# Pass bounds of the experts kept in TensorE's registers

## The chip, the cores and the metric
One core of a Trainium2 chip runs the whole program. The metric is device time in microseconds from the start to the end of one execution. The kernel before took 1514.49 us as the median of three runs (1512.52 to 1516.03).

## The reference
One layer of a diffusion backbone, for 256 latent tokens of width 1024 with 256 context tokens. A mixer (gated linear attention and a long convolution, both gated) comes first, and then the mixture of experts, where the change lies:

```python
logits = (t @ w_router + b_router)
top_val, top_idx = lax.top_k(logits, TOP_K)          # 4 of 32
gates = softmax(top_val), scattered to (256, 32)
for e in range(N_EXPERTS):
    u = t @ w_up[e] + b_up[e]                        # 1024 -> 2048
    glu = jnp.minimum(u[:, 0::2], 7.0)
    lin = jnp.clip(u[:, 1::2], -7.0, 7.0)
    a = glu * sigmoid(1.702 * glu) * (lin + 1.0)
    out += gates[:, e:e+1] * (a @ w_down[e] + b_down[e])
```

All values are float32. An expert's weights are 8 MB (up) and 4 MB (down), so the 32 experts have 384 MB of them, nearly all that the kernel reads.

## The kernel before, in words
The mixer runs in the first 500 us or so. Then the tokens are routed, and each expert computes only the tokens that chose it. They are packed into passes of 32 tokens: an expert with 70 tokens has three passes. A pass has a number i that counts through all experts; `bounds[q]` to `bounds[q + 1]` are the numbers of the passes of the q-th expert in the order of work. `bounds` is a row of 33 integers in SBUF, written once by VectorE. All engines run loops over these numbers, so the count of passes is known only on the chip, and each engine loads the bounds into registers of its own.

TensorE's program for an expert is `expert(m, s)`: expert 3 m + s, with m a loop of the hardware and s unrolled 0, 1, 2. It loads the lower and upper bound (line 842), then runs a loop of `up` passes and a loop of `down` passes over the same numbers.

- `up` (line 796): bias by a small bfloat16 matmul (line 801, the first of an expert), eight chunks of weights with 4 column groups each (line 806), then it gathers the tokens of the next pass (lines 763 and 770) and turns this pass's activations (line 815).
- `down` (line 818): first it scatters the result of the pass before (line 777), then it waits for VectorE's copy of the activations and multiplies by four chunks u = 0 to 3 (line 829). A float32 matmul appears as two loads and two matmuls, so one u has 16 matmuls in the trace. After u = 1 it turns the spread matrix for the scatter (line 836); at its end it waits until ScalarE has evacuated that (line 838).

Weights come in chunks of 1 MB through a ring of 18 places, one and a half experts. SyncE issues them in order (`group`, line 355). A chunk may be fetched once the one that lay there was used in the last pass of its expert; for that TensorE counts up `up_used` after each chunk of `up`, and `down_used` after each u. So an expert with several passes frees its places only in the last pass, and one with a single pass frees all at once. The order of the experts mixes both.

SyncE, VectorE and ScalarE load the bounds for themselves in their own loops, and are not touched by the change.

Of the kernel before, what the change touches and what calls it, by code (L numbers as in the profile page):

```python
# [37 lines left out]
E = 32  # L38
SLOTS = 32
MAXI = 64  # L40
# [63 lines left out]
def build_program(nc, vecs, cons, xt, zt, hw, hw4, window, wmix, wr, wgk, wrouter, brouter,  # L104
                  wexp, bup, bdown, out):
    with ExitStack() as ctx:
        made = {}

        def sem(name):
            if name not in made:  # L110
                made[name] = ctx.enter_context(nc.semaphore(name))
            return made[name]
# [30 lines left out]
        def region(r, n=1):  # L143
            at = PLACE.index(r)
            assert PLACE[at:at + n] == list(range(r, r + n))
            return regions[:, at:at + n, :].rearrange("p r n -> p (r n)")
# [12 lines left out]
        def half(b, h):  # L159
            return bank[b][:, h * 256:h * 256 + 256]  # L160
# [72 lines left out]
        bounds = region(10)[0:1, 704:704 + E + 1].bitcast(I32)  # L233
# [147 lines left out]
        def _(pe):  # L381
# [391 lines left out]
            def scatter():  # L773

                for b in range(2):
                    for q in range(4):
                        last = mm(half(4 + q, b), ysb[32 * q:32 * q + 32, b * P:b * P + P],  # L777
                                  back[32 * q:32 * q + 32, :], start=False, stop=False,
                                  skip_group_check=True)
                last.then_inc(sem("scattered"), 1)  # L780
# [9 lines left out]
            def weights(c, m, s):  # L790

                loaded_sem, before = place_loaded(place(s, c))
                pe.wait_ge(loaded_sem, 32 * m + 16 * (before + turn_of(s, c)))
                return chunks[:, place(s, c) * 2048:place(s, c) * 2048 + 2048]

            def up(i, m, s):

                pe.wait_ge(sem("xe_ready"), i + 1)
                pe.wait_ge(sem("bsel_ready"), i + 1)
                for q in range(4):  # L800
                    mm(bank[0][32 * q:32 * q + 32, :], bsel, bp[:, q * 512:q * 512 + 512],  # L801
                       start=True, stop=False)
                for k in range(KT):
                    w = weights(k, m, s)
                    for q in range(4):
                        last = mm(bank[0][32 * q:32 * q + 32, :], xe[:, k % 2, k // 2, :],  # L806
                                  w[:, q * 512:q * 512 + 512], start=False, stop=(k == KT - 1))
                    last.then_inc(sem("up_used"), 1)
                pe.wait_ge(sem("pick_ready"), i + 2)
                rows()  # L810
                pe.wait_ge(sem("xrow_ready"), i + 2)
                turn_rows()
                pe.wait_ge(sem("a_ready"), i + 1)
                for b in range(2):
                    last = pe.transpose(bank[1][:, b * P:b * P + P], am[:, b * P:b * P + P], ident)  # L815
                last.then_inc(sem("turned"), 1)

            def down(i, m, s):

                pe.wait_ge(sem("y_ready"), i + 1)
                pe.wait_ge(sem("back_ready"), i + 1)
                scatter()
                pe.wait_ge(sem("aT_ready"), i + 1)
                for u in range(4):
                    w = weights(8 + u, m, s)
                    for a in range(2):
                        for q in range(4):
                            last = mm(bank[2][32 * q:32 * q + 32, 0:256], aT[:, a, u, :],  # L829
                                      w[:, a * D + q * 256:a * D + q * 256 + 256],  # L830
                                      start=(u == a == 0), stop=(u == 3 and a == 1))
                    last.then_inc(sem("down_used"), 1)
                    if u == 1:
                        pe.wait_ge(sem("spread_ready"), i + 1)
                        for t in range(TT):
                            last = pe.transpose(bank[1][:, 256 + t * P:][:, 0:P], spread[:, t, :], ident)  # L836
                        last.then_inc(sem("spread_turned"), 1)
                pe.wait_ge(sem("back_ready"), i + 2)

            def expert(m, s):  # L840

                first, end = (pe.value_load(bounds[0:1, bass.ds(3 * m + (s + n), 1)], min_val=n,
                                            max_val=MAXI - 1) for n in range(2))
                with pe.Fori(first, end) as i:
                    up(i, m, s)
                with pe.Fori(first, end) as i:
                    down(i, m, s)

            for part in ((0, 6), (6, E // 3)):
                with pe.Fori(*part) as m:  # L850
                    for s in range(3):
                        expert(m, s)
                if part[0] == 0:

                    pe.wait_ge(sem("bdn_loaded"), 16)
                    for c in range(KT):
                        last = mm(half(4 + c // 2, c % 2), bdn[:, c // 2, c % 2 * P:c % 2 * P + P], gateT,
                                  start=False, stop=False, skip_group_check=True)
                    last.then_inc(sem("bdn_added"), 1)
                    pe.wait_ge(sem("bdn_added"), 1)  # L860
            for s in range(E % 3):
                expert(E // 3, s)
            n = pe.value_load(nitems, min_val=E, max_val=MAXI - 1)
# [825 lines left out]
```

## Time and profile before
| what | value |
|---|---|
| median of three runs | 1514.49 us |
| the profiled execution, time | 1515.68 us |
| its span, first to last instruction | 1513.9 us |
| TensorE busy | 1311.5 us, 87% |
| bytes that DMA moved | 482.48 MB |
| chain that ended last | TensorE 59%, DMA 18%, SyncE's queue 9%, VectorE 7%, issue 4% |
| first matmul of the first expert | 529.5 us |

The span is one execution as the profiler saw it. TensorE's busy share says little here, since matmuls are pipelined and the two halves of the span have different limits.
### The profile page before, as it was taken

Reading aid. Unit: us, or ns where it says so; the run is one execution under the profiler, and the core shown is the slowest. Engines: PE = TensorE matmul, PEld = TensorE weight load, DVE = VectorE, ACT = ScalarE, POOL = GpSimd, SP = SyncE. Lnnn points to the kernel's source line nnn. Section 1 sums busy time; section 2 is a strip of 40 time slices with the busy share of each in tenths; the row PEclk is TensorE's granted clock in tenths of the full one; section 3 lists DMA queues with packets and bytes.
Section 4 is the critical chain, followed back from the end, with each engine's and each line's share of the span. In section 5 each row is a group of like instructions: output and inputs, shape, how many; then the busy total and the mean of one; then the engine's idle time right before and its main releaser. Section 6 shows DMA issues by size and latency. Waiting matters only on the chain.

```text
span 1513.9 us, 29608 instructions
## 1 busy us (share of the span) xinstructions
PE 1311.5 (87%) x11392; PEld 714.8 (47%) x11393; DVE 353.4 (23%) x934; ACT 285.3 (19%) x515; POOL 24.7 (2%) x17
## 2 busy tenths in 40 slices
PE   7999999999999699999999987978888878776665
PEld 3788787888888434343334332322323223222112
DVE  5400335711311412221221211211112112111102
ACT  3001932111200212222121211211111111111101
POOL 1000000000030000000000000000000000000000
PEclk9999999999999799999999999989999899898877
DMA  9722345444357467969999999999999999999994
GB/s 357 293 86 81 137 162 205 176 163 149 125 187 282 163 270 291 404 263 373 400 414 398 422 422 422 421 421 422 422 421 421 422 421 422 422 422 422 422 421 199
DMA packets 68791, 482.48 MB, mean 319 GB/s; under 512 B 7660, under 2 KB 9037, under 8 KB 10734
## 3 DMA queue, kind: packets, MB, share of 16 engines
q1 hardware_dynamic: 68236, 480.30, 78.1%
q10 hardware_dynamic: 386, 1.32, 0.3%
q8 instruction: 33, 0.54, 0.1%
q0 software_dynamic: 128, 0.26, 0.0%
q14 instruction: 8, 0.07, 0.0%
HBM read 480.80 MB, written 1.05 MB: 318 GB/s over the span
## 4 chain that ended last, share of the span: by engine, by line
PE 59%; DMA 18%; SPq 9%; DVE 7%; issue 4%; ACT 3%; DVEq 0%; ACTq 0%
DMA mem<-in_wexp 18%; PE bank L806 16%; PE bank L408 15%; PE bank L829 9%; SPq L322 8%; PE bank L418 5%; PE bank L777 3%; PE bank L426 1%; PE bank L815 1%; DVE mem L1514 1%; DVE mem L1518 1%; PE bank L801 1%; PE bank L659 1%; DVE mem L1509 1%; PE bank L836 1%
## 5 line engine op out<-in xcount | busy, mean ns | idle before, releaser
L806 PE MATMUL bank<-mem 128*32 128x512 f32 x3264 | 422.9, 654 | 81.5 <-DMA mem<-in_wexp 81.5
L408 PE MATMUL bank<-mem 128*128 128x256 f32 x1280 | 280.9, 380 | 1.7 <-DVE mem L1196 1.7
L806 PEld LDWEIGHTS bank<-mem 128*32 128x32 f32 x3264 | 102.0, 114 | 359.0 <-DMA mem<-in_wexp 197.3
L408 PEld LDWEIGHTS bank<-mem 128*128 128x128 f32 x1280 | 242.1, 190 | 38.2 <-issue 6.1
L829 PE MATMUL bank<-mem 128*32 128x256 f32 x3264 | 199.8, 383 | 10.6 <-DMA mem<-in_wexp 10.3
L1508 DVE TENSOR_SCALAR mem<-bank 128x256 f32<-128x256 f32 x51 | 21.7, 425 | 509.9 <-PE bank L806 509.9
L829 PEld LDWEIGHTS bank<-mem 128*32 128x32 f32 x3264 | 96.0, 110 | 92.1 <-issue 26.2
L1075 ACT ACTIVATE mem<-mem 128x256 f32<-128x256 f32 x51 | 21.2, 416 | 455.3 <-DVE mem L1508 455.3
L1075 ACT ACT_TABLE_LOAD x51 | 65.4, 1283 | 44.4 <-issue 44.0
L777 PE MATMUL bank<-mem 32*128 32x256 f32 x832 | 60.5, 404 | 12.7 <-ACT mem L1084 10.1
L418 PE MATMUL bank<-mem 128*128 128x256 f32 x320 | 69.7, 379 | 0.0
L418 PEld LDWEIGHTS bank<-mem 128*128 128x128 f32 x320 | 60.7, 190 | 9.1 <-issue 0.8
L1488 DVE TENSOR_SCALAR mem<-mem 128x128 f32<-128x128 f32 x104 | 31.3, 344 | 143.2 <-PE bank L836 143.2
L763 PE MATMUL bank<-mem,kcx 128*32 128x256 f32 x832 | 60.1, 408 | 1.1 <-DVE kcx L1481 1.1
L1082 ACT ACTIVATE mem<-bank 128x256 f32<-128x256 f32 x51 | 19.6, 384 | 181.7 <-PE bank L836 181.7
L777 PEld LDWEIGHTS bank<-mem 32*128 32x128 f32 x832 | 39.6, 186 | 30.0 <-ACT mem L1084 20.1
L763 PEld LDWEIGHTS bank<-mem,kcx 128*32 128x32 f32 x832 | 29.7, 118 | 45.0 <-issue 37.5
L801 PE MATMUL bank<-mem 96*32 96x512 bf16 x204 | 20.9, 396 | 31.9 <-issue 29.1
L770 PE MATMUL bank<-mem,kcx 128*128 128x128 f32 x104 | 23.1, 304 | 26.1 <-ACT kcx L1060 26.1
L1084 ACT ACTIVATE mem<-bank 128x256 f32<-128x256 f32 x51 | 19.6, 384 | 90.2 <-PE bank L829 90.2
L770 PEld LDWEIGHTS bank<-mem,kcx 128*128 128x128 f32 x104 | 10.6, 142 | 53.5 <-ACT kcx L1060 53.5
L1481 DVE TENSOR_SCALAR kcx<-mem 128x32 f32<-128x32 f32 x104 | 20.1, 238 | 59.7 <-issue 56.1
(272 smaller groups left out, 836.4 us busy)
## 6 DMA issues: line engine op xcount, KB each, us to landing
mem<-in_wexp SPq DMA_DIRECT2D x384, 1024.0 KB, 25.8
mem<-in_wmix SPq DMA_DIRECT2D x68, 1024.0 KB, 6.1
mem<-in_xt SPq DMA_DIRECT2D x4, 512.0 KB, 7.0
mem<-in_window SPq DMA_DIRECT2D x1, 1024.0 KB, 11.8
out_t<-mem SPq DMA_DIRECT2D x8, 128.0 KB, 1.8
mem<-in_cons SPq DMA_DIRECT2D x1, 866.0 KB, 4.8
mem<-in_bup ACTq DMA_DIRECT2D x3, 256.0 KB, 7.2
mem<-in_hw SPq DMA_DIRECT2D x1, 512.0 KB, 9.9
```

Of the source, the lines that this page charges most:

```text
L322: sp.dma_start(chunks[:, where * 2048:where * 2048 + 2048], src).then_inc(place_loaded(where)[0], 16)
L408: last = mm(half(j, m), w[:, k, m * P:m * P + P], rhs[:, k, :], start=(k == 0), stop=(k == KT - 1))
L418: last = mm(half(b, t), lhs[:, k, t * P:t * P + P], w[:, k, :], start=(k == 0), stop=(k == KT - 1))
L763: last = mm(bank[3][32 * q:32 * q + 32, 0:256], pick[:, t, :], tok[:, t, q * 256:q * 256 + 256], start=(t == 0), stop=(t == TT - 1))
L770: last = pe.transpose(bank[3][:, 256 + b * P:][:, 0:P], xrow[:, b * P:b * P + P], ident)
L777: last = mm(half(4 + q, b), ysb[32 * q:32 * q + 32, b * P:b * P + P], back[32 * q:32 * q + 32, :], start=False, stop=False, skip_group_che ...
L801: mm(bank[0][32 * q:32 * q + 32, :], bsel, bp[:, q * 512:q * 512 + 512], start=True, stop=False)
L806: last = mm(bank[0][32 * q:32 * q + 32, :], xe[:, k % 2, k // 2, :], w[:, q * 512:q * 512 + 512], start=False, stop=(k == KT - 1))
L829: last = mm(bank[2][32 * q:32 * q + 32, 0:256], aT[:, a, u, :], w[:, a * D + q * 256:a * D + q * 256 + 256], start=(u == a == 0), stop=(u ...
L1075: act_fn(sg, glu, ACT.Sigmoid, scale=ALPHA).then_inc(sem("sg_ready"), 1)
L1488: ins = ve.tensor_scalar(spread[:, t, :], slots, posI[:, t, bass.ds(i, 1)], gateI[:, t, bass.ds(i, 1)], ALU.is_equal, ALU.mult)
L1508: ve.tensor_scalar(glu, half(0, 0), LIMIT, None, ALU.min).then_inc(sem("glu_ready"), 1)
```

## The change
TensorE gets five registers, `edge[0]` to `edge[4]`, for the bounds 3 m to 3 m + 4. An expert takes its two bounds from them by a copy (`snap`). The bound that the next expert needs is loaded inside the down passes of this one, after the matmuls of u = 0 and in every pass, and at the end of the loop body over m the last two become the first two. The first two are loaded ahead of the loop.

```diff
+            edge = [pe.alloc_register(f"edge{n}") for n in range(5)]
+
+            def load_edge(m, n):
+
+                pe.reg_mov(edge[n], pe.value_load(bounds[0:1, bass.ds(3 * m + n, 1)], min_val=min(n, 1),
+                                                  max_val=MAXI - 1))
+
             def down(i, m, s):
...
                     last.then_inc(sem("down_used"), 1)
+                    if u == 0 and not (isinstance(m, int) and 3 * m + s + 2 > E):
+                        load_edge(m, s + 2)
                     if u == 1:
                         pe.wait_ge(sem("spread_ready"), i + 1)
...
             def expert(m, s):
 
-                first, end = (pe.value_load(bounds[0:1, bass.ds(3 * m + (s + n), 1)], min_val=n,
-                                            max_val=MAXI - 1) for n in range(2))
+                first, end = (pe.snap(edge[s + n], min_val=n, max_val=MAXI - 1) for n in range(2))
                 with pe.Fori(first, end) as i:
                     up(i, m, s)
                 with pe.Fori(first, end) as i:
                     down(i, m, s)
 
+            for n in range(2):
+                load_edge(0, n)
             for part in ((0, 6), (6, E // 3)):
                 with pe.Fori(*part) as m:
                     for s in range(3):
                         expert(m, s)
+                    for n in range(2):
+                        pe.reg_mov(edge[n], edge[n + 3])
```

## Rows read from the trace of the kernel before
The columns of a row are told where its view first comes.

**Rows 1.** Page, part 2: the GB/s that DMA moved, 40 slices.
```profile
GB/s 357 293 86 81 137 162 205 176 163 149 125 187 282 163 270 291 404 263 373 400 414 398 422 422 422 421 421 422 422 421 421 422 421 422 422 422 422 422 421 199
```

**Rows 2.** Windows: stretch, its us, busy us of each engine, PEclk, DMA share, GB/s.
```profile
684.00:746.00 62.00, 57.07 (x688) 24.04 (x680) 13.68 (x44) 12.90 (x24) 0.00 (x0) 1.00 0.98 406
746.00:808.00 62.00, 56.63 (x676) 25.31 (x672) 13.67 (x44) 12.90 (x24) 0.00 (x0) 1.00 0.99 406
809.00:860.00 51.00, 46.24 (x560) 19.64 (x562) 11.24 (x37) 10.50 (x21) 0.00 (x0) 1.00 1.00 416
860.00:1490.00 630.00, 496.22 (x5072) 174.17 (x5064) 101.53 (x326) 95.95 (x178) 0.00 (x0) 0.90 1.01 422
```

**Rows 3.** Windows of 10 us around two standstills of DMA, same columns.
```profile
680.00:690.00 10.00, 8.89 (x130) 4.12 (x126) 1.29 (x5) 2.44 (x4) 0.00 (x0) 1.00 0.46 183
...
800.00:810.00 10.00, 9.41 (x148) 5.21 (x152) 1.78 (x6) 1.19 (x4) 0.00 (x0) 1.00 0.84 334
```

**Rows 4.** Chain of waits in order of time: start us, us, what.
```profile
856.26 1.86 PE bank L829 x32
861.00 24.09 DMA mem<-in_wexp
...
1493.04 1.98 PE bank L829 x16
```

**Rows 5.** Waits of TensorE, 529 to 875 us: us in total, times, longest.
```profile
PE bank L770 <- ACT kcx L1060: 11.0, 22, 0.5
PE bank L801 <- issue: 10.0, 14, 1.6
PE bank L777 <- ACT mem L1084: 5.5, 11, 0.5
```

**Rows 6.** Timeline, TensorE, 847 to 859 us: start, us, instructions, [idle before].
```profile
848.21 1.93 PE L829 MATMUL bank<-mem 128*32 128x256 f32 x32
...
853.96 1.93 PE L829 MATMUL bank<-mem 128*32 128x256 f32 x32
...
856.19 1.93 PE L829 MATMUL bank<-mem 128*32 128x256 f32 x32
858.68 0.40 PE L801 MATMUL bank<-mem 96*32 96x512 bf16 x4 [0.56 <-issue]
```

**Rows 7.** Timeline, TensorE, at the branch back of the loop over m.
```profile
824.71 1.93 PE L829 MATMUL bank<-mem 128*32 128x256 f32 x32
827.75 0.40 PE L801 MATMUL bank<-mem 96*32 96x512 bf16 x4 [1.10 <-issue]
```

**Rows 8.** Sequencer, line 842, plain boundary: duration ns min/median/max, first and last start.
```profile
L842 PEldq FUSED_REGOPS  x3: 51/151/151, 857.3 to 858.1; - x3
L842 PEldq TENSOR_LOAD <-mem x2: 297/299/301, 857.0 to 857.7; - x2
L842 PEldq SEQ_ASSERT  x2: 18/18/18, 857.6 to 858.3; - x2
```

**Rows 9.** Sequencer, lines 838, 844 and 793, same columns.
```profile
L838 PEldq ALU_OP  x1: 32/32/32, 856.7 to 856.7; - x1
...
L844 PEldq MOVE  x1: 29/29/29, 858.4 to 858.4; - x1
...
L793 PEldq FUSED_REGOPS  x1: 37/37/37, 853.4 to 853.4; - x1
```

**Rows 10.** Sequencer, lines 842 and 844, branch back.
```profile
L842 PEldq TENSOR_LOAD <-mem x2: 301/301/301, 826.0 to 826.8; - x2
...
L844 PEldq MOVE  x1: 29/29/29, 827.5 to 827.5; - x1
```

**Rows 11.** Timeline, weight loads of TensorE, 857 to 859 us.
```profile
858.65 0.13 PEld L801 LDWEIGHTS bank<-mem 96*32 96x32 bf16 x4 [1.01 <-issue]
```

**Rows 12.** Groups by line, the same four loads: count, busy us, mean ns.
```profile
L801 PEld LDWEIGHTS bank<-mem 96*32 96x32 bf16 x4 | 0.1, 92 | 1.0 <-issue 1.0
```

**Rows 13.** Page, part 5: the down matmuls, count, busy us, mean ns, idle.
```profile
L829 PE MATMUL bank<-mem 128*32 128x256 f32 x3264 | 199.8, 383 | 10.6 <-DMA mem<-in_wexp 10.3
```

## The prediction
> **What bounds the kernel now.** I read the page's 40 slices first. From the middle of the span on, the DMA engines are full at 421 to 422 GB/s [rows 1], which is the expert weights, 32 experts of twelve 1 MB chunks. The windows make that sharp: from 860 to 1490 us DMA moves 422 GB/s without a hole, from 809 to 860 it moves 416, from 746 to 808 and from 684 to 746 only 406, and around 680 it stands still for half of ten microseconds [rows 2, 3]. The chain of waits says the same: up to 858 us it lies on TensorE, then from 861 on it runs from landing to landing until the last chunk at 1493 [rows 4]. So there are two stages. Before about 808 us TensorE is late, and a weight chunk can't be fetched because its place is still in use; after that the chip only copies weights, and nothing that TensorE saves moves the end. A microsecond saved by TensorE before 808 us lets the transfers restart a microsecond sooner, and the whole copy stage moves with it.
>
> Next the waits of TensorE in the late stage, 529 to 875 us: none is for a transfer. There is ACT's answer in each pass, and 10.0 us ahead of line 801, the first matmul of an expert, with no releaser ("issue") [rows 5]: TensorE's own sequencer is busy. That is what the change aims at. Last I asked for the sequencer's instructions of single lines, which give loads and moves with their starts [rows 8, 9].
>
> **Counting the experts.** In the order of TensorE's timeline, eight experts begin before 808 us (529, 563, 609, 625, 687, 703, 750 and 765 us), with 2, 3, 1, 4, 1, 3, 1 and 3 passes: 18 passes, of which 8 are an expert's first. Between them lie seven boundaries; two of them (625 and 750) are also the branch back of the loop over m.
>
> **Term 1, the loads that go from the boundary.** At the plain boundary near 858 us the first load starts at 857.0 and the move that starts the pass loop at 858.4 [rows 8, 9]: 1.4 us for two loads, each some 0.3 us of TENSOR_LOAD, then 0.15 of register arithmetic and an assertion. The sequencer is ahead there: it finished issuing the last down pass at 856.7 (its add of line 838), while the matmuls run to 858.12 [rows 6, 9]. So of 1.4 us only what sticks out costs anything, the idle of 0.56 [rows 6]; the five plain boundaries before 808 us have rows of the same form with 0.59 to 0.61, and I take 0.60. With two copies of a register (0.1 us each) in the place of the loads, the first weight load of the next expert could issue at 857.4 to 857.6, half a microsecond before the array is free. Nothing is late next: the rows of the pass are gathered one pass ahead, and its bias selection too. 5 x 0.60 = 3.0 us.
>
> At the branch boundary the idle is 1.10 [rows 7] (1.14 and 1.07 at the two that count). The loads run from 826.0 to 827.5 [rows 10], 1.45 us; in their place come two copies and the two moves at the end of the loop body, 0.4 us. The sequencer is ready 1.05 to 1.1 us sooner, so it, not the array, still sets the start, by about 0.1 us. 2 x 1.09 = 2.2 us. Term 1 is 5.2 us.
>
> **Term 2, the load inside the down pass.** It comes after the sixteen matmuls of u = 0. The sequence is: address arithmetic, TENSOR_LOAD, check, assertion, move. From the starts at the boundary (857.7 for the second load, less 0.1 for its address, to 858.4) [rows 8, 9] that is 0.75 us, and with the new move 0.85; some 0.08 more until the next weight load issues. I take 0.9 us in which the sequencer issues nothing. It is hidden as far as the sequencer is ahead of the array. Four weight loads issue in 0.13 us after an empty queue, one being 0.092 long, so a load and its matmul issue about every 13 ns [rows 11, 12]; sixteen pairs take 0.2 us.
> - First pass of an expert: u = 0 starts at 848.21; it waits for VectorE's copy of the activations, which comes after the scatter is done, so the sequencer has no lead. The 32 matmuls of u = 0 and u = 1 take 1.93 us, one of them 0.38 [rows 6, 13]: eight groups of four, 0.22 apart, so u = 1 starts 0.88 after u = 0. After the change it starts 0.2 + 0.9 = 1.1 after, 0.22 to 0.25 later. 8 x 0.25 = 2.0 us lost. Bounds: 0 if the load runs beside the issue, 0.9 if there is no lead at all.
> - Later passes: the sequencer passes its wait for the activations at 853.4 [rows 9], but the array, still at the scatter, starts u = 0 at 853.96 [rows 6]. So the load ends at 853.4 + 0.2 + 0.9 = 854.5, before u = 1 is due at 853.96 + 0.88 = 854.84. Cost 0 for these ten passes. If issue of u = 0 begins only when the array turns to it, 853.96 + 1.1 = 855.06, and each loses 0.22; that bound is 2.2 us in all.
> The half pass after u = 1 gives the sequencer its lead back, since it issues four times faster than the array consumes.
>
> **Term 3, the start.** Ahead of the first expert two loads stay, and two moves and two copies of 0.1 us each join them: 0.35 us lost.
>
> **Sum.** 5.2 - 2.0 - 0.35 = 2.85 us gained by TensorE by 808 us. Does DMA follow? It waits for TensorE around 680 us, at 746 and at 808 [rows 2, 3]. By the first of these 1.0 us is gained, which the long standstill (183 of 422 GB/s in ten microseconds) passes on whole. From 684 to 746 TensorE gains 0.7 more, from 746 to 808 1.2; the holes there are 62 x (1 - 406/422) = 2.35 us each [rows 2], so both fit. The 0.7 us missing from 809 to 860 is beyond TensorE's last restart and I count nothing for it; boundaries from 812 us on are worth nothing at the end, and neither is a load in a pass that waits for a chunk. The profiled execution took 1515.68 us (span 1513.9), 1.2 above the median of the runs, 1514.49. It would become 1512.8, and the median 1511.6.
>
> **Forecast:** 1511.6 us, chance 0.48, own range 1510.6 to 1513. About 0.2% (3.03 us) is what a measurement of this kernel can tell from no change, and the forecast lies just inside it.
>
> **Rivals.**
> *No lead (slower).* If issuing u = 0 takes the sequencer as long as the array needs, every pass, not only the first, pays the 0.9 us. 18 x 0.9 = 16.2, less 4.85: 11.4 us slower, 1525.9. It decides from 4.85 / 18 = 0.27 us per pass. For it: the sequencer is a single stream, and the idle ahead of line 801 shows that it does run out [rows 5]. Against it: it stood 1.4 us ahead at 856.7 [rows 6, 9], and pairs issued 13 ns apart [rows 11, 12]. Chance 0.09.
> The Trainium skill's page "TensorE: Matmul & The Clock Gate" (section "Wait — 56ns, not 53.3ns?") states that with hardware decode off the sequencer spends about 62 ns on each matmul. By an estimate from that page sixteen matmuls would take 0.99 us, more than the array's 0.88, and this rival would be the forecast. The pairs about 13 ns apart [rows 11, 12] do not agree with that mode.
>
> *The copies carry checks (little gained).* The copy names bounds, as the load does. If it emits the load's arithmetic and assertion too (857.3 to 857.7 with the next address, about 0.28 us without it [rows 8]), a boundary keeps 0.57 us. Plain boundaries stay hidden, since the sequencer then comes at 858.0, as the array is free; the two branch boundaries lose 1.1 and the start 0.6. Gain 1.1: 1513.4. For it: the same bounds are written in both. Against: a copied value was checked when it was loaded. Chance 0.15.
>
> *All of it hidden (faster).* The load in a first pass costs nothing: 4.85 us, 1509.6. The holes of 2.35 us just hold the 1.2 and 1.7 us that fall into them. For it: loads at the boundary ran while matmuls ran [rows 6, 8]. Against: no lead after the activations' wait. Chance 0.18.
>
> *It does not reach the end.* The holes at 746 and 808 are partly the ragged end and the start of a transfer, not waiting; only the gain by 680 us counts, with what the first-pass cost leaves: 0.5 us or so, 1514.0. Against it: the chain lies on TensorE up to 858 us [rows 4]. Chance 0.10.
>
> **How the numbers follow.** The forecast's 0.48 lies 0.20 beyond 0.2% and 0.28 within. Faster by over 0.2%: 0.20 + 0.17 = 0.37. Within: 0.28 + 0.15 + 0.10 + 0.01 = 0.54. Slower: 0.09. The range takes the hidden case at its lower end, and at the upper end the copies with checks and the later passes' bound (2.2 us of loss leaves 0.65, 1513.8) with the runs' own spread of some 1.5 us: 1509.4 to 1515.0. The no-lead case stays outside.
>
> **What would show it.** Right: line 842's loads gone from the boundary, idle ahead of line 801 near 0 at plain boundaries and 0.1 at branches; in first passes a hole of 0.2 to 0.25 us between u = 0 and u = 1, none in later ones; DMA at 422 GB/s from some 3 us earlier on, with the last chunk landing as much earlier. Wrong: holes of 0.5 us or more in every pass (no lead), assertions beside the copies, or an earlier standstill end at 808 us with the last chunk landing no sooner.

## The result and the profile after

| | before | after |
|---|---|---|
| median of the comparison, 11 runs each | 1513.66 us (1511.65 to 1517.83) | 1509.92 us (1507.43 to 1511.89) |
| ratio, 95% interval | | 0.9969 [0.9958, 0.9979] |
| the profiled execution, time and span | 1515.68 and 1513.9 us | 1507.6 and 1505.7 us |
| landing of the last weight chunk, counted from the first expert's first matmul | 963.5 us | 957.9 us |

The change gains 0.31%, with the whole interval clear of no change. It was forecast as a gain inside 0.2%. The time of 1509.92 lies inside the whole range of 1509.4 to 1515.0, and below the forecast's own of 1510.6 to 1513. The times of the forecast were counted from 1514.49, though, and the kernel before measured 0.83 us less in this comparison. Counted as a gain, 3.74 us lie between the 2.85 of the forecast and the 4.85 of the rival "all of it hidden".

Four views of after answer to those of before. New line numbers: a down matmul is line 836 (before 829), the load inside the down pass line 822, an expert's two copies line 851, the moves at the end of the loop body line 864.

The page's GB/s over 40 slices ([rows 1] before), then the windows (stretch, its us, busy us of each engine, granted clock, DMA share, GB/s; [rows 2, 3] before):

```profile
GB/s 354 300 87 60 139 165 212 180 138 170 112 215 257 147 264 304 396 316 345 410 423 410 422 422 421 422 422 422 422 421 420 422 422 423 422 422 422 422 422 245
```
```profile
684.00:746.00 62.00, 58.30 (x709) 24.36 (x712) 14.28 (x46) 13.28 (x25) 0.00 (x0) 1.00 0.99 410
746.00:808.00 62.00, 58.31 (x704) 25.16 (x700) 13.68 (x45) 13.28 (x25) 0.00 (x0) 1.00 1.00 414
809.00:860.00 51.00, 48.50 (x574) 19.57 (x570) 10.60 (x35) 10.96 (x19) 0.00 (x0) 1.00 1.01 423
860.00:1485.00 625.00, 502.95 (x4984) 168.06 (x4978) 101.17 (x326) 94.75 (x177) 0.00 (x0) 0.87 1.01 422
...
680.00:690.00 10.00, 9.50 (x130) 4.26 (x130) 1.28 (x5) 2.44 (x4) 0.00 (x0) 1.00 0.59 232
800.00:810.00 10.00, 9.50 (x142) 4.50 (x138) 1.68 (x7) 2.11 (x5) 0.00 (x0) 1.00 0.96 369
```

From 680 to 860 us every stretch moves more than before (232 against 183, 410 against 406, 414 against 406, 369 against 334, 423 against 416), and from 809 us on the copies run at their full rate. The rate of the copy stage itself, 422, has not moved. So the two stages stand as the prediction read them: TensorE late at first, then copies alone.

Waits of TensorE, 529 to 875 us: us in total, times, longest ([rows 5] before):

```profile
PE bank L770 <- ACT kcx L1072: 11.5, 23, 0.5
PE bank L777 <- ACT mem L1096: 5.5, 11, 0.5
PE bank L806 <- DMA mem<-in_wexp: 2.5, 2, 1.4
PE bank L801 <- issue: 1.8, 2, 1.6
```

The wait for "issue" ahead of line 801 has fallen from 10.0 us in 14 places to 1.8 in two, and of these 1.6 is the first expert's start. A wait for weights has appeared instead: TensorE now catches up with the transfers earlier.

How far TensorE is ahead while the transfers still wait for it can be read from the first matmul of the eighth expert, the last to start before 808 us (before, then after):

```profile
765.16 0.40 PE L801 MATMUL bank<-mem 96*32 96x512 bf16 x4 [0.59 <-issue]
```
```profile
761.23 0.40 PE L801 MATMUL bank<-mem 96*32 96x512 bf16 x4
```

Counted from the first expert's first matmul (529.50 and 531.11) that is 235.7 and 230.1 us. Over two profiles of before and three of after, TensorE is 5.3 to 5.6 us ahead here.

TensorE's timeline: start, us, instructions, [idle before]. The first four lines run over a first pass, a later pass and a plain boundary, the last two over a branch back ([rows 6, 7] before):

```profile
553.80 2.06 PE L836 MATMUL bank<-mem 128*32 128x256 f32 x32
...
559.67 1.98 PE L836 MATMUL bank<-mem 128*32 128x256 f32 x32
...
561.95 1.93 PE L836 MATMUL bank<-mem 128*32 128x256 f32 x32
563.70 0.40 PE L801 MATMUL bank<-mem 96*32 96x512 bf16 x4
...
622.73 1.93 PE L836 MATMUL bank<-mem 128*32 128x256 f32 x32
624.48 0.40 PE L801 MATMUL bank<-mem 96*32 96x512 bf16 x4
```

Read the boundaries first. No idle is shown ahead of line 801, and more than that: 561.95 + 1.93 = 563.88, yet line 801 starts at 563.70. It starts 0.18 us ahead of the modelled end of the group before it, at the branch too (622.73 + 1.93 = 624.66 against 624.48). The Trainium skill says why such an overlap can be read at all ("Perfetto Trace Analysis", section "Tensor Engine Instruction (MATMUL, LD_WEIGHTS)"): the end of a matmul in the profile is worked out from its size and is no measured event. Starts are what one may subtract, and the starts here, 1.75 us apart instead of 2.49 in [rows 6], agree.

Now the load. The pair u = 0 and u = 1 lasts 1.93 undisturbed, 2.06 in this first pass, 1.98 in this later one. A small part of that lies inside u = 1; by its start, u = 1 comes 0.99 us after u = 0 in this first pass (554.79), where before it came 0.88 after. The sequencer's rows of line 822 in the first pass show the load itself (duration ns, first and last start):

```profile
L822 PEldq FUSED_REGOPS  x2: 60/114/167, 553.9 to 554.4; - x2
L822 PEldq TENSOR_LOAD <-mem x1: 318/318/318, 554.0 to 554.0; - x1
L822 PEldq SEQ_ASSERT  x1: 26/26/26, 554.6 to 554.6; - x1
L822 PEldq MOVE  x1: 29/29/29, 554.7 to 554.7; - x1
```

It begins at 553.9, while the array took the first matmul of u = 0 at 553.80, and ends with the move at 554.7. The sequencer had thus passed on all sixteen pairs within a tenth of a microsecond of that first start. In the later pass, whose u = 0 starts at 559.67, the rows of the wait for the activations (line 793) and of the load are:

```profile
L793 PEldq FUSED_REGOPS  x1: 37/37/37, 559.1 to 559.1; - x1
L822 PEldq FUSED_REGOPS  x2: 60/106/151, 559.7 to 560.2; - x2
L822 PEldq TENSOR_LOAD <-mem x1: 305/305/305, 559.8 to 559.8; - x1
L822 PEldq MOVE  x1: 29/29/29, 560.5 to 560.5; - x1
```

The wait is passed half a microsecond before u = 0, as [rows 9] had shown, and yet the load begins only when the array has started on u = 0. It is so in all ten later passes before 808 us: the load begins 0.02 us after the first matmul of u = 0, against 0.06 to 0.08 in the first passes. What holds the sequencer for that half microsecond the rows don't show. The copies of an expert at a plain boundary, and the branch:

```profile
L851 PEldq FUSED_REGOPS  x1: 95/95/95, 562.8 to 562.8; - x1
```
```profile
L860 PEldq COMPARE_BRANCH  x1: 218/218/218, 623.6 to 623.6; - x1
L860 PEldq FUSED_REGOPS  x1: 100/100/100, 623.9 to 623.9; - x1
```

Both copies are one instruction of 95 ns, without an assertion, where [rows 8] had two loads, three register operations and two assertions.

The profiled executions differ by 8.1 us, the medians by 3.7. Part of this lies outside the change, and the granted clock shows it. The last weight transfer in the chain of waits (start, us, what), before and then after:

```profile
1466.25 26.75 DMA mem<-in_wexp
```
```profile
1462.23 26.78 DMA mem<-in_wexp
```

It lands at 1493.0 and at 1489.0. Behind it comes the tail: the end of the last pass, the output matmuls, the stores. It took 20.9 us in the profile of before and 16.7 in that of after. Windows from about there on, before and then after:

```profile
1491.00:1500.00 9.00, 6.06 (x49) 3.12 (x40) 2.37 (x7) 3.72 (x8) 0.00 (x0) 0.60 0.06 25
```
```profile
1487.60:1496.00 8.40, 5.68 (x55) 3.91 (x48) 3.33 (x9) 5.03 (x11) 0.00 (x0) 1.00 0.04 16
```

TensorE's clock is mostly at its 1.2 GHz level (0.60) in the one, at 2.4 GHz (1.00) in the other. Both occur with either kernel: a second profile of the kernel before, below, has the short tail, a second one of after the long tail. In the opposite direction, after's first expert starts 1.6 us later (531.1 against 529.5). I therefore count the last landing from the first expert's first matmul. By that measure two profiles of before give 963.5 and 963.8, three of after 957.9, 958.6 and 958.4: 5.4 us gained on average.

### The profile page after: what moved, and what is told of

Its sections match the earlier page's. It is cut to its first block, busy times and chain, and to the rows that moved or that the text cites. A ratio compares the mean times of both kernels' runs of the same rounds, so it can differ in the third digit from the quotient of the medians.

```text
span 1505.7 us, 29616 instructions
## 1 busy us (share of the span) xinstructions
PE 1323.0 (88%) x11392; PEld 706.0 (47%) x11393; DVE 353.5 (23%) x934; ACT 285.3 (19%) x515; POOL 24.7 (2%) x17
## 4 chain that ended last, share of the span: by engine, by line
PE 58%; DMA 17%; SPq 11%; DVE 7%; issue 3%; ACT 3%; DVEq 0%; ACTq 0%
DMA mem<-in_wexp 16%; PE bank L806 15%; PE bank L408 15%; SPq L322 11%; PE bank L836 9%; PE bank L418 5%; PE bank L777 3%; PE bank L815 1%; DVE mem L1526 1%; DVE mem L1530 1%; PE bank L426 1%; DVE mem L1521 1%; PE bank L659 1%; PE bank L437 1%; PE bank L845 1%
## 5 line engine op out<-in xcount | busy, mean ns | idle before, releaser
L806 PE MATMUL bank<-mem 128*32 128x512 f32 x3264 | 437.4, 672 | 88.5 <-DMA mem<-in_wexp 88.5
L806 PEld LDWEIGHTS bank<-mem 128*32 128x32 f32 x3264 | 100.7, 115 | 384.4 <-DMA mem<-in_wexp 220.0
L836 PE MATMUL bank<-mem 128*32 128x256 f32 x3264 | 203.3, 384 | 10.0 <-DMA mem<-in_wexp 9.6
L836 PEld LDWEIGHTS bank<-mem 128*32 128x32 f32 x3264 | 90.6, 109 | 100.7 <-issue 43.0
L1532 DVE COPY mem<-bank 128x256 f32 x51 | 21.7, 425 | 37.6 <-PE bank L815 37.6
```

What stands on the lines that cost most here:

```text
L1532: ve.tensor_copy(kept(i, first), half(1, 0)).then_inc(sem("held"), 1)
```

## The experiments

My theory after the result: only what TensorE saves before 808 us counts, the boundary gives more than I took, and the load costs less. The rivals: the gain comes from late experts, or from the carried lower bound alone; the load is free; or it costs a full 0.9 us wherever the sequencer has no lead. Kernels that were timed together share the runs of before; their medians are of 5 to 12 runs.

**The change again.** Twice, as the companion of the others.

> The changed kernel again, as the mark for the three others. The theory (TensorE's gain until the transfers stop waiting, about 808 us, is what the end gets): 5 plain boundaries at 0.78 us and 2 branch boundaries at 1.28 us, less 0.8 us of holes in first passes and 0.36 us in later ones, is 5.3 us; so 4 to 6 us below the kernel before, ratio 0.9960 to 0.9973. Rival (the 8.2 us between the two spans is real, with 4 us of it behind the last chunk): ratio 0.9946.

> The changed kernel as the mark for the three others on this chip: 4 to 6 us below the kernel before.

Measured: 1509.26 us, ratio 0.9974 [0.9965, 0.9983], and 1509.61, 0.9971 [0.9960, 0.9983]. With the first comparison three ratios of 0.9969 to 0.9974: a gain of 3.9 to 4.7 us.

**Only the experts before the tenth, and only those from the tenth on.** TensorE's loop over m is cut into three parts, and the new form, with its load in the down pass, is used in some of them.

```diff
-            for part in ((0, 6), (6, E // 3)):
+            for part in ((0, 3), (3, 6), (6, E // 3)):
+                now = part[0] in (0,)          # early; (3, 6) for late
...
+                if carried[0]:
                     first, end = (pe.snap(edge[s + n], ...) for n in range(2))
+                else:
+                    first, end = (pe.value_load(bounds[...], ...) for n in range(2))
```

> The change for the experts 0 to 8 alone (m below 3); from m = 3 on both bounds are loaded at the boundary as before. Theory: all that counts lies before 808 us, so the same as the changed kernel within 0.7 us, though 22 boundaries in the copy stage have their idle of 0.6 or more back. Rival (each boundary is worth the same wherever it lies): 8 of 31 boundaries, about 1.2 us below the kernel before.

> The change from m = 3 on alone; experts 0 to 8 load both bounds at the boundary. Theory: no gain, within 0.7 us of the kernel before, with holes in DMA at 746 and 808 us as before. Rival (each boundary is worth the same): about 3.5 us below the kernel before.

Measured: early 1509.01 us, 0.9971 [0.9962, 0.9980], as good as the whole change. The last chunk lands 959.7 us after the first expert's first matmul; why that is 1.4 later than in after on average is taken up below, with the late kernel. Late 1517.27, 1.0018 [1.0009, 1.0027]: no gain at all, and 3.4 us slower than before. The timelines show that each did what it should. Line 801 in the early kernel around the tenth expert:

```profile
806.76 0.40 PE L801 MATMUL bank<-mem 96*32 96x512 bf16 x4
822.89 0.40 PE L801 MATMUL bank<-mem 96*32 96x512 bf16 x4 [1.05 <-issue]
...
853.84 0.40 PE L801 MATMUL bank<-mem 96*32 96x512 bf16 x4 [0.55 <-issue]
```

The idle is back from 823 us on, and it costs nothing. In the late kernel it is the other way round, and the windows of its second profile keep the holes of before (406, 404 and 409 GB/s, where after has 410, 414 and 423):

```profile
684.00:746.00 62.00, 57.04 (x688) 23.99 (x680) 13.67 (x44) 12.90 (x24) 0.00 (x0) 1.00 0.98 406
746.00:808.00 62.00, 56.63 (x676) 25.14 (x672) 13.68 (x44) 12.90 (x24) 0.00 (x0) 1.00 0.97 404
809.00:860.00 51.00, 46.82 (x574) 19.62 (x566) 11.03 (x37) 10.44 (x20) 0.00 (x0) 1.00 0.99 409
```

So what TensorE saves before 808 us gives the gain, and what it saves later gives none. That the late kernel is slower was not foreseen.

**The load twice.**

```diff
                     if u == 0 and not (...):
                         load_edge(m, s + 2)
+                        load_edge(m, s + 2)
```

> The load inside the down pass is done twice in a row. Theory: the sequencer's lead is used up by the first load (holes of 0.02 to 0.16 us are left), so the second costs its whole 0.88 us in each of the 18 passes before 808 us: 15.8 us above the changed kernel, about 10.5 us above the kernel before; u = 0 and u = 1 together last 2.8 to 2.95 us in place of 1.93. Rival (there is lead left, the small holes are something else): under 0.5 us a pass, less than 9 us above the changed kernel.

Measured: 1519.39 us, 1.0044 [1.0030, 1.0058]. The same first pass in its timeline:

```profile
555.37 1.07 PE L836 MATMUL bank<-mem 128*32 128x256 f32 x16
556.98 1.07 PE L836 MATMUL bank<-mem 128*32 128x256 f32 x16 [0.53 <-issue]
```

The hole now shows as idle, in every pass, first or later (21 places in the waits, 10.5 us). u = 1 starts 1.61 us after u = 0. With one load it was 0.99, so a second load costs 0.62 here, and 0.61 to 0.69 over the 18 passes, not the 0.87 that the first one lasts. The direction is that of the rival "no lead": a load begins when u = 0 begins, in later passes too, and so hides behind the 0.88 us of u = 0 alone; what is longer, every pass pays. One load stays about at that point, two are beyond it, and the end follows: some 10 us slower than after, where a second load at the 0.88 us that I had expected, in 18 passes, would make 15.8.

**One load at the boundary.** The lower bound is carried, the upper loaded at the boundary, and nothing is loaded in the down pass.

```diff
-                    if u == 0 and not (...):
-                        load_edge(m, s + 2)
...
+                load_edge(m, s + 1)
                 first, end = (pe.snap(edge[s + n], ...) for n in range(2))
```

> Only the lower bound is carried over; the upper one is loaded at the boundary, none inside the passes. Theory (the sequencer comes to a plain boundary over 0.7 us ahead of the array, so only the second load sticks out): idle ahead of line 801 about 0 at plain boundaries, 0.45 at branches; 5 x 0.62 + 2 x 0.65 = 4.4 us below the kernel before, and no holes in the down passes. Rival (each load costs the same): half of the boundaries' 6.5 us, 3.2 us below, with idle of 0.2 at plain boundaries.

Measured: 1508.03 us, 0.9971 [0.9959, 0.9983], by the medians the same gain. The last matmuls and line 801 at a plain boundary, and line 801 at a branch:

```profile
606.21 1.93 PE L836 MATMUL bank<-mem 128*32 128x256 f32 x32
608.15 0.40 PE L801 MATMUL bank<-mem 96*32 96x512 bf16 x4
...
623.64 0.40 PE L801 MATMUL bank<-mem 96*32 96x512 bf16 x4 [0.43 <-issue]
```

No idle is shown at the plain boundary, but between starts it takes 608.15 - 606.21 = 1.94 us, where the change takes 1.75. One load thus still costs 0.19 to 0.25 us at each of the five plain boundaries before 808 us, and 0.61 at the two branches (0.43 and 0.18); the rival of the expectation had put 0.2 there. No pass has a hole between u = 0 and u = 1. The eighth expert starts 231.5 us after the first, 4.1 to 4.2 us sooner than in before, where the change brings 5.3 to 5.6, and the last chunk lands at 959.7, 3.9 sooner, where the change brings 5.4. So halving the loads at the boundary gives about three quarters of what TensorE gains; the medians, with an interval of over 3 us, don't tell the two apart.

**The load at another place.** In the up pass after chunk 2; and in the down pass between the scatter and the wait for the activations.

```diff
                 scatter()
+                if not (isinstance(m, int) and 3 * m + s + 2 > E):
+                    load_edge(m, s + 2)
                 pe.wait_ge(sem("aT_ready"), i + 1)
...
-                    if u == 0 and not (...):
-                        load_edge(m, s + 2)
```

> As the changed kernel, but the load stands in the up pass after the third chunk, where a matmul of the array takes twice as long as in down and the sequencer is about 18 pairs ahead. Theory: no hole there nor in down; the 1.16 us of holes before 808 us come back, so about 1.1 us below the changed kernel. Rival (a load stops TensorE wherever it stands): 18 holes of 0.05 us or more in up, same time as the changed kernel or slower.

> As the changed kernel, but the load stands in down between the scatter and the wait for the activations. Theory: a first pass waits there anyway (about 1.05 us from scatter to activations, against 0.88 for the load), so its hole goes; in later passes the array still scatters for about 1.08 us, so a hole of at most 0.1 us stays. 0.2 to 0.8 us below the changed kernel. Rival (the load's cost is set by its length alone): same as the changed kernel.

> The load put between the scatter and the wait for the activations of the pass, on this chip beside before. If the gain of 6.7 us is the kernel's own and not that call's: ratio 0.9948 to 0.9962 (1505.6 to 1507.8 against 1513.5), idle ahead of every expert's first matmul -0.18, no pass longer than its 1.93 per pair of groups, and no standstill of the transfers behind 690 us. If part of it was the absence of the short half-clock stretch at the start (1.2 to 1.6 us) and that belongs to the run: up to 1509 with the first expert at 530.6 to 531.2.

Measured: in the up pass 1507.57 us, 0.9962 [0.9949, 0.9976]; behind the scatter 1506.31, 0.9954 [0.9941, 0.9968], and again 1507.43, 0.9960 [0.9947, 0.9973]. First pass, last pass and boundary of the last one:

```profile
554.12 1.93 PE L838 MATMUL bank<-mem 128*32 128x256 f32 x32
...
559.87 1.93 PE L838 MATMUL bank<-mem 128*32 128x256 f32 x32
...
562.10 1.93 PE L838 MATMUL bank<-mem 128*32 128x256 f32 x32
563.85 0.40 PE L801 MATMUL bank<-mem 96*32 96x512 bf16 x4
```

No pass has a hole between u = 0 and u = 1; behind the scatter, the load runs while the engine would wait for the activations anyway (from line 777 to u = 0 it takes 1.10 us here, 1.11 in after). The holes of the change cost what these kernels get back: the last chunk lands 956.8 and 957.3 us after the first expert's first matmul, 957.0 with the load in the up pass, on average 1.3 sooner than in after. With the load behind the scatter the kernel is by its two ratios 6.1 to 7.0 us faster than before; the up pass, at 0.9962, is not told apart from it. Its lead over the change itself was measured side by side once (1506.31 against 1509.61). Of these 3.3 us the landings explain 1.3 to 1.6, where I had expected 0.2 to 0.8 in all. The profiles of the two, 5.4 us apart, differ besides by 1.1 ahead of the first expert and by 2.7 in the tail.

**Why was the late kernel slower?** Three parts with no part carried, beside the kernel before and the late kernel once more.

```diff
-                now = part[0] in (3, 6)
+                now = part[0] in ()
```

> This kernel is cut into three loop parts as the kernel that changes only the experts from the tenth on was (three copies of TensorE's expert loop instead of two), and no part carries its bounds: every expert loads both at its start, as in the kernel before. Question: why was the late-only kernel 3.4 us slower than before, where I expected 0 +- 0.7. Theory A (the cut into three parts costs it): this kernel takes 1516.0 to 1518.0 us against before's 1513.5, its idle time ahead of the experts being as before. Theory B (the carried bounds cost something in the copy stage): this kernel equals before within 0.2% (1512.3 to 1514.9) and its copy stage has the same transfers at the same time. Theory C (the start: a short stretch at half clock at 30 to 51 us, seen in six of ten profiles, puts the first expert 1.2 to 1.6 us later, and the end takes it over): where the stretch is there this kernel's first expert starts at 530.6 to 531.2 and it is 1.2 to 1.6 slower than before; where not, 529.5 to 529.8 and the time of before.

> The kernel before, unchanged, timed and profiled again. Theory C with the stretch as a property of the run: in one profile out of two the short half-clock stretch at 30 to 51 us appears here too and the first expert starts at 530.6 to 531.2 instead of 529.5. Theory C with the stretch as a property of the program: it does not appear, and the first expert starts at 529.4 to 529.7. In both the time is 1513.5 +- 1, ratio 1.000 +- 0.001, and the last transfers stand still near 746.3 and 808.6 us as in the first profile.

> The kernel that carries the bounds only from the tenth expert on, again. If its loss was of that chip or that call: 1513.5 +- 1. If it is the kernel's own: 1516.3 to 1517.8 (ratio 1.0015 to 1.0028). By theory C its first expert starts at 530.9 +- 0.2 again if the stretch belongs to the program, and the last weight transfer comes 963 us later as before.

Measured: three parts without the change 1517.87 us, 1.0025 [1.0016, 1.0034]; before 1513.59, 1.0005 [0.9991, 1.0018]; late again 1516.68, 1.0020 [1.0011, 1.0030]. So it is the cut into three parts that costs (theory A), not the carried bounds (theory B). Early and late kernel must be set against this control, then. By the last landing the early one is 5.5 us ahead of it (959.7 against 965.2), as after is of before, and the late one nothing (965.0 and 965.1). By the two ratios to before the early kernel is 0.0054 x 1513.4 = 8.2 us faster than its control, but these carry the tail as well.

What makes up the cost is found in part. The transfers from 820 to 900 us, by queue, of the kernel in three parts:

```profile
q1 hardware_dynamic: 4614, 33.64, 100.9%
q8 instruction: 4, 0.07, 0.3%
```

Four program fetches of 16 KB stand there which the kernel before does not have; 64 KB at 421 GB/s are 0.16 us. The Trainium skill names this size as the line of the engines' instruction cache ("Advanced Engine Details and Errata", section "ISA Cache"), and 0.07 MB in four packets agree. But the loss is larger. Against the first expert the last chunk lands 1.4 to 1.7 us later than in the two profiles of before. Of this 0.3 is lost by the second expert already; the rest is lost in one place. In the copy stage chunks land 2.5 us apart, in all fourteen profiles. The profile of before has one exception, an interval of 3.95 us from 1096.4 to 1100.3, in which the first program fetch of its second part starts (1097.4). All ten profiles of kernels in two parts have this one interval, of 3.7 to 4.2 us, each with that fetch in it. The four of kernels in three parts have two: one of 3.6 to 3.95 us at a later fetch (1160 to 1171 us), and a new one of 3.7 to 3.9 us at the border of the new part, in which the first of the four fetches starts (here at 833.6, between landings at 832.5 and 836.2). The new one sets the chunks behind it back by 1.2 to 1.4 us. So place and size are shown. That a fetch is the cause rests on one standing at each of these intervals; other fetches pass without one, and why 16 KB should cost so much was not tested. The remaining 2 us or so of the medians lie ahead of the first expert and in the tail. The profiled runs with the short tail took 1512.66 us (before) and 1514.89 (three parts), 2.2 apart; but of the runs timed with them 26 of 29 of before took under 1515 us, and only 3 of 12 of the kernel in three parts. Windows of the tail in its profile and in the late kernel's second one, which took 1516.67:

```profile
1494.00:1503.00 9.00, 6.25 (x63) 4.05 (x62) 3.83 (x10) 5.41 (x12) 0.00 (x0) 1.00 0.05 21
```
```profile
1494.00:1503.00 9.00, 6.07 (x41) 4.03 (x40) 3.23 (x8) 5.03 (x11) 0.00 (x0) 0.67 0.02 7
```

Behind the last landing, a granted clock of 1.00 goes with a tail of 16.7 us, one of 0.67 with 19.5. Why one kernel meets the lower level in more of its runs than another stays open.

Of theory C, the short stretch at half clock (granted clock 0.50, somewhere between 29 and 53 us) belongs to the run: of the two profiles of the load behind the scatter the first has none and starts its first expert at 529.6, the second has it and starts at 531.3. It is not the only cause of a later start, since the second profile of before has none and starts at 530.4 instead of 529.5.

## Why the prediction was wrong, step by step

**What bounds the kernel** was right: the copy stage kept its 422 GB/s, the early part alone gave the whole gain, the late part none. So were the passing on to the end and the copies without checks.

**Term 1 (5.2 us) was too small.** I took the boundary's gain as the idle shown, 0.60 and 1.09, as if the array had to run empty before line 801. It doesn't: next to each other the groups start 0.18 us ahead of a modelled end. A plain boundary gives 0.60 + 0.18 = 0.78. At the branch I held the sequencer to be 0.1 us late, with two copies and two moves of 0.1 us each; they are two fused instructions of 100 ns (line 860) and 52 ns, the sequencer is in time, and a branch gives 1.10 + 0.18 = 1.28. 5 x 0.78 + 2 x 1.28 = 6.5 us.

**Term 2 (-2.0 us) was too large.** The load lasts 0.79 to 0.90 us, as taken (0.9). The issue of the sixteen pairs was the mis-sized part: from two rows on four weight loads I had the load begin 0.2 us after the array starts on u = 0, and it begins 0.06 to 0.08 after. The eight first passes before 808 us lose 2.06, 2.02, 2.09, 2.02, 2.03, 2.00, 2.01 and 2.01 less 1.93 each, in sum 0.80 us, 0.10 a pass instead of 0.25. The ten later passes, costed at nothing, lose 0.01 to 0.05 each, 0.36 in all. The size was nearly right there, the reason was not: I let the load end before u = 1 is due because the sequencer passes its wait half a microsecond early, but the load begins 0.02 us after u = 0 starts, as in the bound I had set aside. That bound gave 0.22 a pass because of the same 0.2 us of issue. That the loss is so small is therefore luck: the load is about as long as u = 0, and two loads show what a longer one costs.

**Term 3 (-0.35 us)** was nothing that can be seen: from line 770 to the first line 801 it takes 2.27 to 2.32 us in three profiles of after, 2.29 and 2.30 in two of before.

**The sum** is then 6.5 - 0.8 - 0.4 = 5.3 us instead of 2.85. It agrees with the eighth expert's 5.3 to 5.6 and the last landing's 5.4. The whole sum, loss in later passes included, erred towards a smaller gain: by 1.3 in term 1, by 0.8 in term 2, by 0.35 in term 3. The time came out where the rival "all of it hidden" had put it (4.85 us, 1509.6), by luck: the medians gained less than that, the kernel before ran 0.83 us below the 1514.49 that the rival was counted from, and the load is not hidden, the boundary gives more. That the comparisons show 3.9 to 4.7 us rather than 5.3 goes with the tail and with the first expert, which starts at 530.7 to 531.2 in three profiles of after and at 529.5 and 530.4 in two of before. Of after's 11 runs 3 took 1507.4 to 1507.7, like the profiled one with its short tail, and 8 took 1509.5 to 1511.9, like the two profiles with the long one (1510.26 and 1511.25); while most runs of before lie between 1511.7 and 1514.7, around its profile with the short tail (1512.66).

**The rivals.** "No lead" was wrong in its reason, slow issue: all sixteen pairs had left the sequencer less than 0.1 us after the first one started. The 62 ns per matmul that I quoted from the Trainium skill ("TensorE: Matmul & The Clock Gate", section "Wait — 56ns, not 53.3ns?") as its support, by which sixteen matmuls would take 0.99 us, hold there for hardware decode off and are not what this trace shows. That every pass pays is what two loads do. "The copies carry checks" fails on line 851. "It does not reach the end" fails on the windows from 746 to 860 us.

The chances followed from the size: with the terms as measured the forecast would have been on the other side of 0.2%.

## What to carry to other kernels

Gaps between groups of matmuls are to be taken between starts, not as the idle shown: where a wait goes, the next group moves up to its start in an undisturbed row, here 0.18 us more per boundary, nearly a third on top of 0.60. Register loads belong where the engine waits for another one anyway, and a load placed behind u = 0 is hidden only as far as u = 0 lasts. A control with the same cut in the program is needed when one part of a loop is changed alone, since a further copy of the loop has a price of its own.

## What was not expected of the hardware

- TensorE's sequencer was through with sixteen pairs of weight load and matmul 0.02 to 0.08 us after the array had started on the first of them, which needs 0.88 us for them; and in the later passes not before that, though it had passed its wait 0.54 us ahead.
- A second load from SBUF right behind the first one adds 0.61 to 0.69 us, the first one alone lasts 0.79 to 0.90.
- A taken branch of a loop took 0.218 us on TensorE's sequencer, more than twice the copy of both bounds (0.095).
- The granted clock behind the last transfer moves the end by 2.7 to 4.3 us between profiles of one kernel, about as much as the whole change shows.
- For each further part of the loop one program fetch of 16 KB went with an interval of 3.6 to 4.2 us between two landings instead of 2.5, in all fourteen profiles, and the weights didn't get it back.
